# An encoder layer on eight cores: the opening's first operations in another order, the convolutions' odd transform added by TensorE, the last expert pairs summed by TensorE, and the first expert's gather ahead of the other picks

## The chip, the cores and the metric

The kernel is one launch on the eight cores of one Trainium2 chip. The metric is the device time in microseconds (us) of the slowest core. PE is TensorE, DVE is VectorE, ACT is ScalarE, POOL is GpSimd and SP is the engine that only issues transfers.

## The reference

One encoder layer for 512 tokens of width 2048, cut to what matters here:

```python
h   = layer_norm(x)
q, k, v, hy = split(h @ w_in)                      # 2048 -> 1024 + 256 + 256 + 3072
attn = windowed_gqa(q, k, v, rel_bias, sink)       # band of 128 tokens
# filters: two sine layers over the positions, then w3, a decay, a norm over taps, an rfft
hid = sin(fr1 * (z @ w1 + b1)); hid = sin(fr2 * (hid @ w2 + b2))
kf  = rfft(two_sided((hid @ w3) * decay / sum_of_abs))
v, x1, x2 = split(short_conv(hy))
for o, gate in enumerate((x1, x2)):                # two long convolutions
    v = gate * (irfft(rfft(v, n=2 * L) * kf[:, o], n=2 * L)[:L] + v * hy_bias[o])
h = layer_norm(alpha * h + group_rms_norm(concat(attn, v)) @ w_out)
# per token and head (8): the 16 best of 128 x 128 key pairs
s1, s2 = query halves @ subkeys;  e, g = top16(s1 + s2), softmax
out = sum over 8 x 16 picks of  g * gelu(U[e] . h) * V[e]
h = layer_norm(alpha * h + out)
```

## The kernel before

**Work split.** Heads and channels are shared out to the cores for the projection; from the mixing on each core owns 64 tokens. With two halves of the heads on the 128 partitions, a partition has 64 picks: each pick is a row of U and a row of V, 16 KB together.

**The opening** (`opening_stage`). Every engine walks one list, `opening_tasks()`, and takes the tasks that are its own: layer norm of x in four blocks of 128 tokens (statistics L611), the filter network ("hidden": product L501 or L505, six VectorE operations of `sine_argument` from L585 to L592, the sine on ScalarE L707), GpSimd's sums and differences of w3 ("w3"), the "taps" products (L524, L526), their scale, the products with w3's mixes and the filters' spectra (L557). Since the list sets the order on every engine, moving a task moves it on all of them. `keep_clock` (L272) runs products of idle columns, two passes for each of its count.

**The projection** multiplies the normed rows by w_in. Each weight block is split into high and low parts (L141 ScalarE, L147 VectorE), with three products (L323 to L325).

**The convolutions** (`LongConvs`). They are 16 pieces: 2 convolutions, 4 blocks of 256 columns, 2 halves of the frequencies. A piece is the transform of the even tokens and of the odd tokens, four products each (`transform_half`, L767), into two pairs of PSUM banks. ScalarE copies the even pair to SBUF (L1341), VectorE forms even + odd and even - odd (`fold`, L1347 and L1348), multiplies by the filter's spectrum (L1359 to L1365), GpSimd combines (L1380 to L1388), TensorE transforms back (L1333) and VectorE gates (L1372). `STEPS` is TensorE's order, `READS` VectorE's.

**Own tokens** (`Mixing`). Of the second convolution only the core's tokens are transformed back, in two halves (`back`, L1439), gated, normed, turned (L1477) and multiplied by w_out (L1515). `SecondNorm` and `Routing` follow: queries (L1688), key scores, and per head group VectorE's best 8, next 8, the pairs and their rows of U and V (L1749 to L1812), eight picks of the first group at a time.

**SP's queue** holds the loads in program order. Four loads wait for the last convolution piece (`u_ready` 16), the next two for the first own product, others for later steps; so a wait holds back every load behind it.

**The experts** (`Experts`). GpSimd gathers 60 picks as pairs of rows, 2 MB each (L1902), into seven places in turn; the first gather waits for the first eight picks. VectorE takes the dot with h (L1944), ScalarE the gelu and the gate (L1968, L1971), VectorE adds weight times row (L1994) into one of two sums. The U rows of the last four picks are gathered early, their V rows last, the very last in four quarters. TensorE folds the two head halves at the end: the first sum (L2024), two of the last V rows (L2029), the second sum (L2034). The final norm takes statistics (L234) of the first two quarters, then of the other two.

## Time and profile before

| quantity | value |
|---|---|
| median of three runs | 987.39 us (986.99 to 1002.63) |
| the profiled execution | 985.43 us; span of its slowest core 983.9 us |
| spans of the cores | 970.3 to 983.9 us, mean granted clock 0.791 to 0.798 |
| busy shares of the span | PE 56%, DVE 68%, ACT 27%, POOL 23% |
| moved by DMA | 238.55 MB, mean 242 GB/s |
| the chain that ended last | DMA 32%, PE 13%, DVE 6% of the span |

The shares are means over stages with different limits, so the stages are to be read one by one: opening to 134 us, projection to 431, convolutions to about 515, own tokens, norm and picks to 571, gathers to 967, and the tail.

### The profile page before, as it was taken

How to read it: one execution, taken by the hardware profiler on the slowest of the kernel's cores; microseconds unless marked ns; L12 is line 12 of the kernel's file. 1: busy time of each engine (PE TensorE's matmuls, PEld its weight loads, DVE VectorE, ACT ScalarE, POOL GpSimd, SP SyncE). 2: the span in 40 equal slices, each digit the busy share in tenths (PEclk: the TensorE clock that was granted, in tenths of full speed). 3: DMA queues.
4: the chain of work that ended last, by engine and by line, in shares of the span. 5: the costliest groups of instructions: out<-in, count | busy, mean ns of one | idle time of the engine just before them, and what ended most of it. 6: DMA issues, size and time to landing. Idle time of an engine off the chain costs nothing.

```text
span 983.9 us, 9803 instructions; the slowest of 8 cores (970.3 to 983.9 us)
## 1 busy us (share of the span) xinstructions
PE 548.1 (56%) x2836; PEld 432.5 (44%) x2836; DVE 671.7 (68%) x964; ACT 262.3 (27%) x491; POOL 230.1 (23%) x180
## 2 busy tenths in 40 slices
PE   4788869999999998999996970000000000000004
PEld 3577658888777776788872750000000000000001
DVE  4889844655545546649784455897798779977866
ACT  1677634433433435420000221210011001100000
POOL 2355540000000000017561011351114111415410
PEclk9999999999999999999997995555555555555556
DMA  8646358554445336559459779999999999999994
GB/s 208 161 140 181 125 157 234 176 170 153 141 135 170 102 113 180 163 171 352 162 172 334 272 248 335 335 345 338 345 347 337 345 338 344 333 350 345 343 341 156
DMA packets 40969, 238.55 MB, mean 242 GB/s; under 512 B 5449, under 2 KB 10889, under 8 KB 28628
## 3 DMA queue, kind: packets, MB, share of 16 engines
q0 software_dynamic: 9968, 134.22, 39.6%
q1 hardware_dynamic: 30948, 103.70, 33.3%
q8 instruction: 24, 0.39, 0.2%
q14 instruction: 29, 0.24, 0.1%
HBM read 227.95 MB, written 9.96 MB: 242 GB/s over the span
## 4 chain that ended last, share of the span: by engine, by line
DMA 32%; PE 13%; DVE 6%; issue 4%; ACT 0%; DVEq 0%; POOL 0%; POOLq 0%; ACTq 0%
DMA expert_pair_work<-peer_uv,picks 15%; DMA expert_pair_w_out<-peer_uv,picks 7%; DMA expert_pair_x<-peer_uv,picks 6%; PE banks L767 4%; DMA expert_pair_v<-peer_uv,picks 3%; PE banks L1333 3%; DVE expert_sums L1994 3%; PE banks L1515 1%; PE banks L1688 1%; PE banks L272 0%; DVE products L1361 0%; PE banks L2029 0%; PE banks L2024 0%; PE banks L1611 0%; PE banks L1439 0%
## 5 line engine op out<-in xcount | busy, mean ns | idle before, releaser
L272 PE MATMUL banks<-ones_sb 128*128 128x128 f32 x122 | 17.8, 308 | 325.0 <-DVE expert_sums L1994 323.3
L272 PEld LDWEIGHTS banks<-ones_sb 128*128 128x128 f32 x122 | 16.7, 220 | 328.0 <-issue 328.0
L147 DVE TENSOR_TENSOR in_w_split<-raw_weights,in_w_split 128x1024 fp32r<-128x1024 f32 x86 | 101.8, 1222 | 39.8 <-ACT in_w_split L141 39.6
L323 PE MATMUL banks<-h0T_split,in_w_split 128*128 128x512 f32 (+1 forms) x320 | 121.4, 379 | 11.1 <-DVE in_w_split L147 9.3
L325 PE MATMUL banks<-h0T_split,in_w_split 128*128 128x512 f32 (+1 forms) x320 | 120.8, 378 | 0.0
L324 PE MATMUL banks<-h0T_split,in_w_split 128*128 128x512 f32 (+1 forms) x320 | 120.8, 377 | 0.0
L141 ACT ACTIVATE in_w_split<-raw_weights 128x1024 fp32r<-128x1024 f32 x88 | 89.2, 1053 | 38.1 <-DMA raw_weights<-w_in 31.8
L1380 POOL TENSOR_TENSOR products<-products,imaginary_part 128x512 f32<-128x512 f32 x15 | 19.1, 1272 | 317.1 <-DVE products L1361 317.1
L1944 DVE SCALAR_TENSOR_TENSOR expert_pair_work<-expert_pair_work,h 128x2048 f32<-128x2048 f32 x27 | 61.9, 2291 | 36.2 <-DMA expert_pair_work<-peer_uv,picks 36.2
L1968 ACT ACTIVATE expert_weights<-expert_dots 128x1 f32<-128x1 f32 x60 | 12.2, 203 | 273.2 <-DVE expert_pair_work L1944 126.8
L323 PEld LDWEIGHTS banks<-h0T_split,in_w_split 128*128 128x128 f32 x320 | 61.1, 191 | 24.4 <-issue 13.8
L557 PE MATMUL banks<-taps_sum_difference,filter_dft 128*128 128x256 f32 x256 | 60.8, 384 | 8.8 <-DVE spectrum_piece L659 7.6
L325 PEld LDWEIGHTS banks<-h0T_split,in_w_split 128*128 128x128 f32 x320 | 61.1, 191 | 10.2
L324 PEld LDWEIGHTS banks<-h0T_split,in_w_split 128*128 128x128 f32 x320 | 61.0, 191 | 10.2
L1994 DVE SCALAR_TENSOR_TENSOR expert_sums<-expert_pair_work,expert_weights,expert_sums 128x2048 f32<-128x2048 f32 x27 | 63.4, 2349 | 0.7 <-ACT expert_weights L1971 0.7
L1902 POOL DMA_INDIRECT expert_pair_work<-peer_uv,picks x27 | 34.5, 1279 | 123.8 <-DVE expert_sums L1994 122.8
L1095 DVE TENSOR_TENSOR edges<-edge_taps,banks 128x7 f32<-128x7 f32 x16 | 2.6, 163 | 85.1 <-ACT conv L1194 85.1
L767 PE MATMUL banks<-v_tok,dft 128*128 128x256 f32 x256 | 56.5, 379 | 0.4 <-PEq L820 0.4
L557 PEld LDWEIGHTS banks<-taps_sum_difference,filter_dft 128*128 128x128 f32 x256 | 47.1, 190 | 18.0 <-issue 12.2
L767 PEld LDWEIGHTS banks<-v_tok,dft 128*128 128x128 f32 x256 | 48.5, 190 | 7.4 <-issue 0.8
L1944 DVE SCALAR_TENSOR_TENSOR expert_pair_w_out<-expert_pair_w_out,h 128x2048 f32<-128x2048 f32 x16 | 36.6, 2290 | 17.4 <-DMA expert_pair_w_out<-peer_uv,picks 17.4
L1902 POOL DMA_INDIRECT expert_pair_w_out<-peer_uv,picks x16 | 24.3, 1519 | 66.7 <-DVE expert_sums L1994 66.2
(304 smaller groups left out, 1197.6 us busy)
## 6 DMA issues: line engine op xcount, KB each, us to landing
raw_weights<-w_in SPq DMA_DIRECT2D x88, 512.0 KB, 5.1
spectra<-spectrum_piece SPq DMA_DIRECT2D x16, 512.0 KB, 3.3
filter_spectrum<-spectra SPq DMA_DIRECT2D x16, 512.0 KB, 6.0
h<-x SPq DMA_DIRECT2D x4, 1024.0 KB, 13.8
w_out_rows<-w_out SPq DMA_DIRECT2D x4, 1024.0 KB, 12.1
wq_in_Y<-peer_wq SPq DMA_DIRECT2D x4, 1024.0 KB, 10.5
wq_in_w_out<-peer_wq SPq DMA_DIRECT2D x4, 1024.0 KB, 16.3
w_pairs<-f_w SPq DMA_DIRECT2D x8, 256.0 KB, 7.6
```

The lines of the kernel that those rows point to most:

```text
L141: act.activation(self.part(i, 0), self.raw[:, i % RAW, :], ACT.Copy).then_inc(self.hi_ready, 1)
L147: engine.tensor_tensor(self.part(i, 1), self.raw[:, i % RAW, :], self.part(i, 0).bitcast(F32), ALU.subtract).then_inc(self.lo_ready[i % 2], 1)
L272: pe.matmul(bank[:, 0:P], ones[:, :], ones[:, :], start=True, stop=True)
L323: pe.matmul(out, hi, xs[:, 0, k, 0:cols], start=k == 0, stop=False)
L324: pe.matmul(out, hi, xs[:, 1, k, 0:cols], start=False, stop=False)
L325: mm = pe.matmul(out, lo, xs[:, 0, k, 0:cols], start=False, stop=k == KC - 1)
L557: mm = pe.matmul(piece_ps[:, i % 2, par, part * UNIT:(part + 1) * UNIT], dft[:, 2 * par + x, at:at + P], sums[:, u % 2, part, 2 * par + x, :],
L767: mm = pe.matmul(out[:, part, :], dft[:, 2 * par + x, part * 2 * P + j * P:part * 2 * P + (j + 1) * P], z_tok[:, 2 * par + x, c * UNIT:(c ...
L1333: mm = pe.matmul(out[:, b, :], self.idft[:, f, b * P:(b + 1) * P], self.Y[:, c, f % 2, f // 2, b // 2, :], start=f == 0, stop=f == 3)
L1902: pool.indirect_dma_start(self.place(n).rearrange("p x c -> p (x c)"), None, a["peer_uv"], bass.IndirectOffsetOnAxis(self.routing.picks[:, ...
L1944: return dve.scalar_tensor_tensor(row, row, 1.0, self.h1[:, :], ALU.mult, ALU.mult, accum_out=self.dots[:, n:n + 1]).then_inc(self.dotted, 1)
L1994: dve.scalar_tensor_tensor(sums, self.place(n)[:, 1, :], self.weights[:, n:n + 1], sums, ALU.mult, ALU.add).then_inc(self.summed, 1)
```

## The change

Four things. (1) The opening's list: the filter network's two products and sines first, statistics of x later, the bias product behind the taps; GpSimd's first two mixes wait for the sine arguments; w3 is loaded ahead of x; ScalarE's Sine table is loaded at the start; TensorE runs idle columns from the start. (2) A piece's odd half is accumulated by TensorE on the even half in the same banks, once ScalarE has copied the even half (doubled); VectorE's fold is then one subtraction. The first own product moves ahead of the last two pieces, and parts of the own tokens' work between VectorE's last pieces. (3) The first pick is made from the best key of each half, ahead of the next eight, and the first gather waits for it alone. (4) One sum in place of two; the last four pairs and the last four V rows are weighted and summed by TensorE, in the order of quarters 0, 2, 1, 3.

```diff
-    tasks = [("hidden", 0)] + stats(0) + [("w3", 0), ("w3", 1), ("hidden", 1), ("hidden_parts", 0), ("bias", 0)]
-    tasks += [("taps", m) for m in range(TT)] + [("abs", 0), ("abs", 1)]
+    first = stats(0)
+    tasks = [("hidden", 0), ("w3", 0), ("hidden", 1), first[0], ("hidden_parts", 0), ("w3", 1), first[1], ("taps", 0),
+             first[2], ("taps", 1), first[3], ("taps", 2), ("taps", 3), ("abs", 0), ("bias", 0), ("abs", 1)]
...
+            load_w3(0)
             load_x(0)
-            load_w3(0)
...
-            pe.wait_ge(landed, 16 * N_NET)
+            pe.wait_ge(idle_set, 1)
+            keep_clock(pe, turn_ps, idle, 7)
+            pe.wait_ge(positions_landed, 32)
                         pe.matmul(misc_ps[0:NFILT, :], w1s[:, :], z[:, :], start=True, stop=True).then_inc(misc_ready, 1)
+                        keep_clock(pe, turn_ps, idle, 20)
+                        pe.wait_ge(landed, 16 * N_NET)
                         pe.wait_ge(sines, 1)
                         pe.matmul(misc_ps[:, :], w2s[:, :], hidden[0:NFILT, :], start=True, stop=True
                                   ).then_inc(misc_ready, 1)
-                        pe.wait_ge(constants_landed, 48)
-                        keep_clock(pe, turn_ps, consts["ones"], 30)
+                        keep_clock(pe, turn_ps, idle, 14)
...
+                    if i < 2:
+                        pool.wait_ge(reduced, i + 1)
+            act.wait_ge(eps_set, 1)
+            act.activation(std[:, 0:1], eps[:, :], ACT.Sin)
...
+                           z_tok[:, 2 * par + x, c * UNIT:(c + 1) * UNIT], start=first and part == 0 and x == 0,
+                           stop=x == 1, skip_group_check=True)
+    STEPS += [("piece", 12), ("piece", 13), ("own", 0), ("piece", 14), ("piece", 15)]
...
+        if par == 0:
+            if m >= self.NP:
+                pe.wait_ge(self.gated, 4 * (c + 1))
+        else:
+            pe.wait_ge(self.even_kept, m + 1)
+        transform_half(pe, self.banks("piece", m)[:, 0:2, :], self.dft, self.z_tok, c, j, par, first=par == 0
+                       ).then_inc(self.u_ready if par else self.even_ready, 1)
+    def tensor(self, pe, own_back):
+        pe.sem_inc(self.even_ready, 1)
+        pe.sem_inc(self.u_ready, 1)
+        last = None
+        for step, (kind, i) in enumerate(self.STEPS):
+            if step == 0:
+                continue
+            if kind == "piece":
+                self.bank_free(pe, step)
+                self.half_piece(pe, i, 0)
+            if last is not None:
+                self.half_piece(pe, last, 1)
+            last = i if kind == "piece" else None
+            if kind != "piece":
+                self.bank_free(pe, step)
+                (self.back if kind == "back" else own_back)(pe, i)
+        self.half_piece(pe, last, 1)
...
-        act.wait_ge(self.u_ready, m + 1)
+        act.wait_ge(self.even_ready, m + 1)
         if m >= 2:
             act.wait_ge(self.folded, m - 1)
-        act.activation(self.even[:, m % 2, :, :], self.banks("piece", m)[:, 0:2, :], ACT.Copy).then_inc(self.even_kept, 1)
+        act.activation(self.even[:, m % 2, :, :], self.banks("piece", m)[:, 0:2, :], ACT.Copy,
+                       scale=1.0 if m == 0 else 2.0).then_inc(self.even_kept, 1)
     def fold(self, dve, m):
         even, out = self.even[:, m % 2], self.banks("piece", m)
         plus, minus = out[:, 0:2, :], out[:, 2:4, :]
         dve.wait_ge(self.even_kept, m + 1)
-        dve.tensor_tensor(plus, even, minus, ALU.add)
-        dve.tensor_tensor(minus, even, minus, ALU.subtract).then_inc(self.folded, 1)
+        dve.wait_ge(self.u_ready, m + 1)
+        if m == 0:
+            dve.tensor_tensor(plus, even, minus, ALU.add)
+            dve.tensor_tensor(minus, even, minus, ALU.subtract).then_inc(self.folded, 1)
+        else:
+            dve.tensor_tensor(minus, even, plus, ALU.subtract).then_inc(self.folded, 1)
...
+        pe.wait_ge(self.convs.y_ready, LongConvs.NP + 4 * c + 3)
+        for f in (0, 2, 1, 3):
+            if f == 1:
+                pe.wait_ge(self.convs.y_ready, LongConvs.NP + 4 * c + 4)
...
+        if g == 0:
+            link(last)
+            self.first_pick(dve, link)
+        link(dve.tensor_copy(first, self.best_i[:, 0, :, 0]))
+        dve.scalar_tensor_tensor(self.picks[:, 0:1], self.part_f[:, 0, 0:1], float(NKEYS), self.part_f[:, 1, 0:1],
+                                 ALU.mult, ALU.add).then_inc(self.first_picked, 1)
...
-        if n in (0, 8):
+        if n == 0:
+            pool.wait_ge(self.routing.first_picked, 1)
+        elif n in (1, 8):
             pool.wait_ge(self.routing.picked, n // 8 + 1)
...
+        if n >= self.LATE:
+            act.wait_ge(self.weighted, n + 1)
+            act.activation(self.pair_weights[:, n - self.LATE, :], self.consts["fold"][:, 0:OWN], ACT.Identity,
+                           scale=self.weights[:, n:n + 1]).then_inc(self.pairs_ready, 1)
...
+    def add_on_tensor(self, pe, row, x, q, last=False):
+        return pe.matmul(self.result(q), self.pair_weights[:, x, :], row[:, q * 512:(q + 1) * 512], start=False, stop=last)
+        keep_clock(pe, self.acc[:, 0, :], self.consts["ones"], 6)
+        pe.wait_ge(self.summed, self.LATE)
+        for q in self.QUARTERS:
+            pe.matmul(self.result(q), fold, self.out[:, q * 512:(q + 1) * 512], start=True, stop=False)
+        for n in range(self.LATE, self.PAIRS):
+            keep_clock(pe, self.acc[:, 0, :], self.consts["ones"], 4)
+            pe.wait_ge(self.pairs_ready, n - self.LATE + 1)
+            for q in self.QUARTERS:
+                self.add_on_tensor(pe, self.place(n)[:, 1, :], n - self.LATE, q)
+        pe.wait_ge(self.last_pairs_ready, 1)
+        for x in range(3):
+            pe.wait_ge(self.v_landed[x], 16)
+            for q in self.QUARTERS:
+                self.add_on_tensor(pe, self.last_v(x), self.PAIRS - self.LATE + x, q)
+        for q in self.QUARTERS:
+            pe.wait_ge(self.quarter_landed[q], 16)
+            self.add_on_tensor(pe, self.last_v(3), self.PAIRS - self.LATE + 3, q, last=True).then_inc(self.folded, 1)
...
-            dve.wait_ge(self.folded, 3 + x)
+            dve.wait_ge(self.folded, 2 * x + 2)
...
+            for k in range(2):
+                mixing.product(pe, k)
             mixing.back(pe, 1)
-            for k in range(3):
-                mixing.product(pe, k)
+            mixing.product(pe, 2)
...
             mixing.gate(dve, link, 0)
+            convs.multiply(dve, 14)
+            mixing.normalise(dve, link, 0)
+            convs.imaginary(dve, 15)
+            mixing.weigh(dve, 0)
+            convs.real(dve, 15)
             dve.wait_ge(convs.y_ready, 2 * LongConvs.NP - 1)
             convs.combine(dve, 2 * LongConvs.NP - 1)
-            mixing.normalise(dve, link, 0)
-            mixing.weigh(dve, 0)
             mixing.gate(dve, link, 1)
...
-                experts.add(dve, n - 1)
-            experts.add(dve, Experts.PAIRS - 1)
-            experts.add_last(dve)
```

In the rows below, an engine's instructions stand in its order, with the semaphores each waits for. The semaphores of late stages reuse the numbers of early ones, and are printed under the early names.

TensorE at the start, before: L501 and L505 are the filter network's products, L272 idle columns, L512 the bias, L524 and L526 the taps.

```order
L501 MATMUL banks<-posT_sb,w_sb 64x512 [waits filter_net_landed]
L505 MATMUL banks<-filter_hidden,w_sb 128x512 [waits sines_ready]
L272 MATMUL banks<-ones_sb 128x128 [waits constants_landed]
L272 MATMUL banks<-ones_sb 128x128 x29
L512 MATMUL banks<-bucket_onehot_sb,rel_bias_sb 8x512 [waits bias_tables_landed,sines_ready]
L524 MATMUL banks<-w_hi,hidden_parts 128x512 [waits hidden_split_ready,w3_split_ready]
L526 MATMUL banks<-w_lo,hidden_parts 128x512
L524 MATMUL banks<-w_hi,hidden_parts 128x512
```

TensorE at the start, with the change (L507, L513, L531 and L533 are the same products):

```order
L272 MATMUL banks<-idle_columns 128x128 [waits idle_columns_set]
L272 MATMUL banks<-idle_columns 128x128 x6
L507 MATMUL banks<-posT_sb,w_sb 64x512 [waits positions_landed]
L272 MATMUL banks<-idle_columns 128x128 x20
L513 MATMUL banks<-filter_hidden,w_sb 128x512 [waits filter_net_landed,sines_ready]
L272 MATMUL banks<-idle_columns 128x128 x14
L531 MATMUL banks<-w_hi,hidden_parts 128x512 [waits hidden_split_ready,w3_split_ready]
L533 MATMUL banks<-w_lo,hidden_parts 128x512
L531 MATMUL banks<-w_hi,hidden_parts 128x512
L533 MATMUL banks<-w_lo,hidden_parts 128x512
L531 MATMUL banks<-w_hi,hidden_parts 128x512 [waits taps_decayed]
```

The idle columns moved ahead of the products and between them, and the bias product went from before the taps to behind them.

TensorE at the end of the convolutions, before: L767 transforms, L1439 is the first own product, L1499 attention's, L1477 the own tokens' turn.

```order
L767 MATMUL banks<-v_tok,dft 128x256 [waits real_products_ready,convolution_gated]
L767 MATMUL banks<-v_tok,dft 128x256 x7
L767 MATMUL banks<-v_tok,dft 128x256 [waits convolution_gated]
L767 MATMUL banks<-v_tok,dft 128x256 x7
L1439 MATMUL banks<-output_spectrum,idft 32x256 [waits real_products_ready,output_spectrum_ready]
L1439 MATMUL banks<-output_spectrum,idft 32x256 x15
L1499 MATMUL banks<-attn_out_halves,fold_sb 64x512 [waits real_products_ready]
L1499 MATMUL banks<-attn_out_halves,fold_sb 64x512 x3
L1477 MATMUL banks<-ident_sb,own_gated 128x128 [waits own_normed]
L1477 MATMUL banks<-ident_sb,own_gated 128x128
```

And with the change (L781, L1493 the same):

```order
L781 MATMUL banks<-v_tok,dft 128x256 [waits input_even_kept]
L781 MATMUL banks<-v_tok,dft 128x256 x3
L781 MATMUL banks<-v_tok,dft 128x256 [waits input_even_kept]
L781 MATMUL banks<-v_tok,dft 128x256 x3
L1493 MATMUL banks<-output_spectrum,idft 32x256 [waits real_products_ready,output_spectrum_ready]
L1493 MATMUL banks<-output_spectrum,idft 32x256 x7
L1493 MATMUL banks<-output_spectrum,idft 32x256 [waits output_spectrum_ready]
L1493 MATMUL banks<-output_spectrum,idft 32x256 x7
L781 MATMUL banks<-v_tok,dft 128x256 [waits convolution_gated]
L781 MATMUL banks<-v_tok,dft 128x256 x3
L781 MATMUL banks<-v_tok,dft 128x256 [waits real_products_ready,convolution_gated]
L781 MATMUL banks<-v_tok,dft 128x256 x3
```

Each half piece is now four products with a wait of its own, and the first own product stands between the pieces.

TensorE at the tail, before:

```order
L272 MATMUL banks<-ones_sb 128x128 [waits w3_sum_difference_ready]
L272 MATMUL banks<-ones_sb 128x128 x3
L2024 MATMUL banks<-expert_sums,fold_sb 64x512 [waits w3_sum_difference_ready]
L2024 MATMUL banks<-expert_sums,fold_sb 64x512 x3
L2029 MATMUL banks<-expert_pair_x_4146,expert_pair_weights 64x512 [waits w3_landed1,norm0_cols_landed]
L2029 MATMUL banks<-expert_pair_x_4146,expert_pair_weights 64x512 x3
L2029 MATMUL banks<-expert_pair_work_4147,expert_pair_weights 64x512 [waits decay_landed3]
L2029 MATMUL banks<-expert_pair_work_4147,expert_pair_weights 64x512 x3
L2034 MATMUL banks<-expert_sums,fold_sb 64x512 [waits w3_landed2] x4
```

With the change, from the last of the four pairs to the end; w_out, x and work are places for gathered rows:

```order
L272 MATMUL banks<-ones_sb 128x128 x4
L2073 MATMUL banks<-expert_pair_w_out_4172,expert_pair_weights 64x512 [waits bias_tables_landed]
L2073 MATMUL banks<-expert_pair_w_out_4172,expert_pair_weights 64x512 x3
L2073 MATMUL banks<-expert_pair_x_4166,expert_pair_weights 64x512 [waits idle_columns_set,decay_landed1]
L2073 MATMUL banks<-expert_pair_x_4166,expert_pair_weights 64x512 x3
L2073 MATMUL banks<-expert_pair_x_4166,expert_pair_weights 64x512 [waits decay_landed0]
L2073 MATMUL banks<-expert_pair_x_4166,expert_pair_weights 64x512 x3
L2073 MATMUL banks<-expert_pair_work_4167,expert_pair_weights 64x512 [waits w3_sum_difference_ready]
L2073 MATMUL banks<-expert_pair_work_4167,expert_pair_weights 64x512 x3
L2073 MATMUL banks<-expert_pair_work_4167,expert_pair_weights 64x512 [waits filter_net_landed]
L2073 MATMUL banks<-expert_pair_work_4167,expert_pair_weights 64x512 [waits x_landed2]
L2073 MATMUL banks<-expert_pair_work_4167,expert_pair_weights 64x512 [waits x_landed3]
```

All weighting and summing of the last rows has moved into TensorE's products; the last quarters have a wait each.

## Rows read from the trace of the kernel before

**Rows 1.** the page's 40 slices of the span, busy tenths of the DMA engines.

```profile
DMA  8646358554445336559459779999999999999994
```

**Rows 2.** busy time by stage (length, PE, PEld, DVE, ACT, POOL, clock, DMA share, GB/s).

```profile
431.00:500.00 69.00, 68.67 (x318) 60.26 (x319) 57.34 (x88) 8.54 (x14) 44.67 (x36) 1.00 0.66 229
...
571.00:967.00 396.00, 23.35 (x154) 14.60 (x151) 310.82 (x321) 46.55 (x148) 101.48 (x70) 0.52 0.99 341
```

**Rows 3.** the same view around the gathers: shares of the DMA engines.

```profile
560.00:565.00 5.00, 5.00 (x78) 4.35 (x76) 3.97 (x21) 3.42 (x5) 0.00 (x0) 1.00 0.03 11
...
570.00:572.00 2.00, 2.00 (x22) 1.30 (x19) 1.58 (x6) 0.00 (x0) 1.53 (x2) 1.00 0.30 74
...
967.00:968.00 1.00, 1.00 (x4) 0.29 (x3) 1.00 (x1) 0.00 (x0) 0.00 (x0) 0.50 0.28 111
```

**Rows 4.** the timeline of the opening: start us, us, engine, line, operation.

```profile
6.67 0.80 DVE L585 TENSOR_SCALAR sin_arg<-banks,filter_cols 64x512 f32<-64x512 f32 x1 [5.48 <-PE banks L501]
...
10.71 1.28 ACT L707 ACT_TABLE_LOAD   x1 [10.71 <-DVE sin_arg L592]
...
11.83 2.47 DVE L611 BATCH_NORM_STATS2 norm_stats<-h 128x6 f32<-128x512 f32 x4 [1.20 <-DMA h<-x]
...
12.78 2.04 PE L505 MATMUL banks<-filter_hidden,w_sb 64*128 64x512 f32 x2 [6.22 <-ACT filter_hidden L707]
...
14.93 0.81 DVE L585 TENSOR_SCALAR sin_arg<-banks,filter_cols 128x512 f32<-128x512 f32 x1 [0.27 <-PE banks L505]
...
16.48 8.62 PE L272 MATMUL banks<-ones_sb 128*128 128x128 f32 x60 [1.66 <-DMA fold_sb<-fold]
...
19.81 0.76 DVE L592 TENSOR_SCALAR sin_arg<-sin_arg 128x512 f32<-128x512 f32 x1
...
25.98 0.51 PE L524 MATMUL banks<-w_hi,hidden_parts 128*128 128x512 f32 x1
...
26.16 0.68 DVE L606 TENSOR_TENSOR bias_rows_sb<-banks,band_mask_sb 8x512 f32<-8x512 f32 x1 [3.12 <-PE banks L512]
```

**Rows 5.** VectorE's groups: count, then busy us, mean ns, idle before.

```profile
L1348 DVE TENSOR_TENSOR banks<-input_even,banks 128x512 f32<-128x512 f32 x16 | 11.0, 689 | 0.0
```

**Rows 6.** the timeline of the last convolution pieces.

```profile
497.19 13.98 PE L767 MATMUL banks<-v_tok,dft 128*128 128x256 f32 x64
...
500.95 0.60 ACT L1341 ACTIVATE input_even<-banks 128x512 f32<-128x512 f32 x1 [9.76 <-PE banks L767]
...
511.09 1.93 PE L1439 MATMUL banks<-output_spectrum,idft 128*32 128x256 f32 x32
...
511.24 0.33 SPq L2138 DMA_DIRECT2D w_out_rows_dft<-w_out  x1
```

**Rows 7.** the chain that ended last, at the own tokens: start us, us.

```profile
524.17 0.66 PE banks L1477 x2
...
524.83 3.57 PE banks L1439 x32
...
528.40 5.41 PE banks L1515 x24
```

**Rows 8.** the timeline at the first pick and its gather.

```profile
561.34 0.28 DVE L1752 FIND_INDEX8 best_i<-best,key_scores 128x8 uint32<-128x128 f32 x1
...
568.81 1.11 POOL L1902 DMA_INDIRECT expert_pair_x<-peer_uv,picks  x1 [49.71 <-DVE picks L1812]
```

**Rows 9.** the timeline of the tail.

```profile
959.03 2.29 DVE L1944 SCALAR_TENSOR_TENSOR expert_pair_w_out<-expert_pair_w_out,h 128x2048 f32<-128x2048 f32 x1 [1.33 <-DMA expert_pair_w_out<-peer_uv,picks]
...
963.74 3.69 PE L2024 MATMUL banks<-expert_sums,fold_sb 128*64 128x512 f32 x8 [3.85 <-DVE expert_sums L1994]
...
973.87 1.30 DVE L234 BATCH_NORM_STATS2 norm_stats<-banks 128x6 f32<-128x512 f32 x2 [2.44 <-PE banks L2034]
```

**Rows 10.** the chain that ended last, at TensorE's last sums.

```profile
971.71 1.76 PE banks L2034 x8
```

**Rows 11.** busy time in a window in which TensorE does nothing.

```profile
515.00:520.00 5.00, 0.00 (x0) 0.00 (x0) 4.61 (x7) 0.00 (x0) 3.75 (x3) 0.84 0.98 306
```

126 lines of the change are left out of this document (47 added, 79 removed).

## The prediction

> **What bounds the kernel now.** I read the page's slices first [rows 1]: the DMA row is mixed until about 560 us and stands at 9 from then to the end. So the kernel has two halves with different limits. The windows by stage [rows 2] give the split: up to 500 us TensorE is the bound (68.67 of 69 us busy in the convolutions, at the full clock); from 571 to 967 us the 16 DMA engines are 0.99 busy at 341 GB/s, while VectorE is busy 311 of 396 us. The gather stage can therefore only start earlier, not run faster. The reader is to see three places in which time can be won: ahead of TensorE's bound work (the opening), in the hole between the last weight load and the first gathered byte, and behind the last gathered byte.
>
> The hole is in the DMA windows [rows 3]: the share is 0.03 in 560 to 565 us, so the loads end at about 560.2, and 0.30 in 570 to 572, so gathered data flow from about 571.4. That is 11.2 us of idle DMA. The gathers then need 396 us, up to 967.3 (share 0.28 in the last window). Behind that stand 16.6 us of tail.
>
> **The opening.** Its head is one chain [rows 4]. First argument pass: 6.67 to 10.71, 4.0 us. Then ScalarE loads its Sine table, 1.28. Then TensorE's second product, cold, 2.04. VectorE begins the second pass at 14.93 and ends it at 20.57 (the last operation starts at 19.81 and takes 0.76): 5.6 us for the same six operations, with GpSimd's weight mixing beside them. The first tap product starts at 25.98, because TensorE runs 60 passes of idle columns from 16.48 for 8.62 us and then the bias product.
> - The table goes to the start, where ScalarE has nothing to do: 1.28 off.
> - Seven idle products now precede the first product. They are 14 passes; at the mean of the 60 (0.144 us) 2.0 us, so from a clear in the first 1.5 us they end near 3.5, well ahead of the 6.67 at which VectorE takes the first product; that time I leave. Twenty more follow it; 40 passes take 5.7 us and lie beside the 4.0 us pass and the sine. If they raise the clock, the second product takes about 1.0 in place of 2.04, as every product here halves with the clock: 1.0 off. Nothing off is the other end; I take 1.0.
> - GpSimd's first two mixes wait for the arguments and no longer run beside the whole second pass: between 0 and 1.6 off. I take the full 1.6, as the first pass had the same operations and took 4.0.
> - That moves the second argument up by 3.9 us. The first tap gains more, because the 14 idle products (28 passes, 4.0 us) end before the split is ready, and the bias product stands behind the taps: with the split at 19.1 the tap starts at 19.3, 6.7 us sooner.
> - Of these, VectorE gives back three statistics (2.47 us for four, so 1.85) and the bias sum (0.68), now between the first tap and the first scale: 2.5.
>
> Net **4.2 us**, bounds 1.3 (the table alone) and 6.7 (the moved work fits in VectorE's waits). The loop behind it waits for engines far more than for loads, which are issued in the first 20 us in both kernels, so I carry it to the end.
>
> **The convolutions.** One VectorE add per piece goes (the mean of that group is 689 ns, 15 of 16 pieces keep one fold operation) [rows 5]. TensorE's work stays: the last four pieces take 13.98 us, so 1.75 a half piece [rows 6]. New is a wait: the odd half may start only when ScalarE has copied the even half. The copy takes 0.60 and began 0.3 behind the piece; with the way back about 1.0 to 1.2. The next even half (1.75) is issued ahead of the odd half and covers it. Only once do I find the copy late by its own wait, for VectorE's fold two pieces back, 0.5 us at piece 5.
>
> TensorE's order changes at the end: the first own product (1.93 at full clock) now precedes the last two pieces. The last piece so ends at 511.1 + 1.9 + 0.4, near 513.4, **2.25 us later**. That matters, for the sync queue waits there for the last piece before it issues the last-but-one group of weights (511.24 in the trace), and from there on 15 loads of 1 MB keep the DMA engines full until 560.2. So the weights end 2.25 us later, at 562.4.
>
> **From the last piece to the gather.** The path through the own tokens gets shorter. After VectorE's last combine these stood in a row and now run ahead of it [rows 7]: the first half's turn (0.66), half of the own product (of 3.57 us at half clock, 1.8), and two of three products (of 5.41 us, 3.6, if the first ones were no longer than their wait). I count 5 to 6 us of path, and about 1 more for the twelve idle passes taken out around the second norm.
>
> The pick: the first indices are known at 561.62 (561.34 and 0.28), and the first gather issues at 568.81 behind eight finished picks [rows 8]. Two small operations (0.6) and the same 0.9 to GpSimd put it at 563.1, 5.7 sooner in the old frame. So the path offers some 12 us. The weights don't: their end at 562.4 is the earliest time from which gathers have the engines alone. The old hole of 11.2 closes, less the 2.25: **9.0 us**. The path needs only 3.3 us of its 6 or 7 for that, since the first gather's 2 MB (6.1 us at 341 GB/s) bridge the time until the second. The lower bound is 5.7 (the pick alone), the upper 11.2 (weights not later).
>
> **The tail.** Now [rows 9, 10]: the last pair's dot starts at 959.03 and takes 2.29. VectorE's sums, then TensorE's first fold at 963.74, at half clock (3.69 for 8 passes; 1.76 for 8 at the end, at full clock), bring TensorE's end to 973.5, 6.2 behind the last byte. After the change the last dot ends at 961.3 as before, ScalarE makes the weight by 962.4, and TensorE owes 20 products of 512 columns. At the full clock one is two passes, 0.44, so 8.8: 971.2. At half clock for the first five or so, 973.4. TensorE has idle columns and the three earlier pairs to do before, one pair about every 6 us, of which products (1.8) and idle columns (8 passes, near 1) fill some 2.6, so its gaps stay near 3.4 us. In 515 to 520, where TensorE does nothing for 5 us, the mean granted clock is 0.84, between 1.0 (2.4 GHz) and 0.5 (1.2 GHz), so it fell only within that stretch [rows 11]. That is close; I take the full clock: 2.3. The order of quarters lets the first row statistic run ahead of the last product: half of 1.30, 0.65. Sum **2.9 us**, bounds 0.7 (half clock, the statistic alone) and 5.7 (TensorE waits only for the last byte).
>
> **Sum.** 4.2 + 9.0 + 2.9 = 16.1 off the profiled execution's 985.43 (span 983.9), 969.3. The median of the runs shown is 987.39, 1.96 above it, so 971.3; I say **971 us**, 1.7% faster. About 2% is what a measurement of this kernel can tell from no change, so this counts as within.
>
> **A rule against it.** [rows 2] show TensorE at clock 1.00 over the whole convolution stage, without gaps. The Trainium skill ("TensorE: Matmul & The Clock Gate", section "A second HAM failure mode: psum-queue depth-cycling") tells of a kernel whose TensorE paused so often between groups of products, as it cycled through PSUM banks, that its clock swung between half and full. By that rule the 15 new waits could do the same here and the time would be the first rival's. The trace so far shows no pause in this stage, and a wait covered by 1.75 us of work leaves none; so I keep the full clock.
>
> **Rivals.**
> - *The clock falls in the convolutions.* Decides if the odd halves do wait. Price: the own product takes 1.93 at full and 3.57 at half clock, a factor 1.85, on the 82 us from 431 to 513: up to 70 us, 1041 us. Slower than before from 19 us of work at half clock on. Against it: the cover above, and a clock that outlives the start of 5 idle us [rows 11]. Chance 0.03.
> - *The copies are not covered.* Each piece then shows 0.5 to 1.0 us, 15 times, 7 to 15 us, and as the last piece moves, so do the weights: 978 to 986. The same times come out if the opening's gain drowns in the loop behind it and the tail stays at half clock. For it: the fold two pieces back is already once late. Chance 0.23.
> - *All three at the good end.* The opening's moved work is covered, the last loads catch up, TensorE waits for the last byte: 6.7 + 11.2 + 5.7 = 23.6, 963.8. For it: VectorE has waits in the opening's first unit. Chance 0.20 for under 967.6.
> - The forecast, 967.6 to 977: 0.54.
>
> The range 963 to 981 holds the forecast, most of the good end, and the lighter half of uncovered copies. Faster by over 2%: 0.20; slower by over 2%: 0.03; within: 0.77.
>
> **What would show it.** The first tap at 19 to 20 us and the first scale about 4 us sooner; products of the projection 4 us sooner. In the convolutions TensorE near 100% with clock 1.00, and the last piece 82 us behind their start (now 79.8). No DMA window under 0.9 between the weights and the gathers, and a first gather issued ahead of the first eight picks. From last byte to end 13.6 us in place of 16.6. Wrong would be: a hole that stays (then the path, not the weights, sets the start), pauses ahead of odd halves, a granted clock of 0.5 in the last fold, or a loop in the opening whose pace eats the 4 us.

## The result, and the profile after

The changed kernel takes **978.9 us** (median; 977.67 to 980.99) beside 987.19 us (986.87 to 1002.63) for the kernel before. The ratio is 0.9915, 95% interval 0.9889 to 0.9941: 0.9% faster, 8.3 us where 16.1 were forecast. The time lies in the range, and within 2% as said, but above the forecast's own 967.6 to 977. On a second chip (`changed_again`, below) it was 971.8 beside 983.8, ratio 0.9883 (0.9832 to 0.9933), 12.0 us. Some executions of every kernel are slower, with a lower granted clock on half or all of the chip; the times and means in the experiments leave these out, and on the third chip, where cores 0 to 3 showed it each time, cores 4 to 7 alone are compared.

The profiled execution took 980.99 us. From the page of the changed kernel: the span, and the row of its 40 slices that answers to [rows 1].

```profile
span 979.4 us, 9994 instructions; the slowest of 8 cores (961.3 to 979.4 us)
...
DMA  7646358655445336659549979999999999999994
```

The view by core (span, then mean granted clock) shows why one core is not enough.

```profile
core 5: 961.3 us, clock 0.803
core 6: 979.4 us, clock 0.799
core 7: 968.2 us, clock 0.801
```

Six of the eight cores end within 7 us of each other, at 964.7 to 971.5; core 6 ends 8 us after the next and so sets the time alone. The mean span of the eight fell from 979.0 to 968.8 us, 10.2; the slowest fell by 4.5 only. The prediction's terms, worked out core by core from the two traces (start before to start after, or length before to length after):

| stretch (us) | predicted | mean of 8 cores | slowest (core 1 before, core 6 after) |
|---|---|---|---|
| first tap product starts | -6.7 | 26.5 to 19.5 | 25.98 to 19.18 |
| first scale of x starts | -4.2 | 33.6 to 28.7 | 33.1 to 28.4 |
| first wide product starts | -4.2 | 136.1 to 133.8 | 134.3 to 134.5 |
| convolutions start | -4.2 | 423.7 to 422.5 | 426.8 to 424.0 |
| their start to the last piece | +2.25 | 84.4 to 86.8 | 84.4 to 86.8 |
| their start to the last gathered byte | -9.0 | 542.1 to 534.7 | 541.7 to 540.4 |
| last byte to the end | -2.9 | 13.1 to 11.6 | 15.4 to 15.0 |

("Last byte" is the last gathered packet here, 1.2 us behind the 967.3 that the prediction estimated from a window. The convolutions start with their first transform, at 426.8 on core 1; the prediction counted from 431.3.) Busy time by stage on core 6 with the change, to be read against [rows 2]; the columns are those of that group.

```profile
424.00:500.00 76.00, 75.27 (x350) 65.77 (x349) 50.91 (x77) 10.93 (x18) 45.27 (x36) 1.00 0.66 214
...
571.00:967.00 396.00, 49.20 (x265) 28.95 (x267) 297.79 (x307) 45.99 (x149) 103.66 (x69) 0.55 0.97 334
```

TensorE still has no pause in the convolutions, at clock 1.00. From 571 us on the DMA share is now 0.97, not 0.99: on this core a hole of another kind has opened behind the first gathers.

### The profile page after: what moved, and what is told of

The parts are those of the page before. It is cut to its first block, busy times and chain, and to the rows that moved or that the text cites. A ratio compares the mean times of both kernels' runs of the same rounds, so it can differ in the third digit from the quotient of the medians.

```text
span 979.4 us, 9994 instructions; the slowest of 8 cores (961.3 to 979.4 us)
## 1 busy us (share of the span) xinstructions
PE 576.7 (59%) x2922; PEld 450.6 (46%) x2922; DVE 647.1 (66%) x942; ACT 262.4 (27%) x495; POOL 231.3 (24%) x180
## 4 chain that ended last, share of the span: by engine, by line
DMA 34%; PE 11%; DVE 5%; issue 4%; POOL 1%; DVEq 0%; ACT 0%; SPq 0%; POOLq 0%; ACTq 0%
DMA expert_pair_work<-peer_uv,picks 12%; DMA expert_pair_w_out<-peer_uv,picks 7%; DMA expert_pair_x<-peer_uv,picks 5%; DMA expert_pair_v<-peer_uv,picks 5%; PE banks L781 5%; DMA w_out_rows_dft<-peer_wq 4%; PE banks L1371 3%; DVE expert_sums L2063 3%; PE banks L1569 1%; PE banks L2073 1%; POOL expert_pair_work L1966 0%; PE banks L1493 0%; POOL expert_pair_w_out L1966 0%; DVE expert_pair_w_out L2008 0%; PE banks L1743 0%
## 5 line engine op out<-in xcount | busy, mean ns | idle before, releaser
L272 PE MATMUL banks<-ones_sb 128*128 128x128 f32 x86 | 13.5, 308 | 292.5 <-DVE expert_sums L2063 292.5
L272 PEld LDWEIGHTS banks<-ones_sb 128*128 128x128 f32 x86 | 11.8, 214 | 298.6 <-issue 298.6
L2031 ACT ACTIVATE expert_weights<-expert_dots 128x1 f32<-128x1 f32 x60 | 12.1, 202 | 263.2 <-DVE expert_pair_work L2008 118.1
L1966 POOL DMA_INDIRECT expert_pair_work<-peer_uv,picks x27 | 38.6, 1428 | 146.0 <-DVE expert_sums L2063 125.5
L563 PE MATMUL banks<-taps_sum_difference,filter_dft 128*128 128x256 f32 x256 | 65.2, 405 | 11.7 <-DVE spectrum_piece L668 11.7
L325 PEld LDWEIGHTS banks<-h0T_split,in_w_split 128*128 128x128 f32 x320 | 61.1, 191 | 10.2
L326 PEld LDWEIGHTS banks<-h0T_split,in_w_split 128*128 128x128 f32 x320 | 61.0, 191 | 10.2
L2063 DVE SCALAR_TENSOR_TENSOR expert_sums<-expert_pair_work,expert_weights,expert_sums 128x2048 f32<-128x2048 f32 x26 | 61.0, 2347 | 4.3 <-ACT expert_weights L2034 4.3
L563 PEld LDWEIGHTS banks<-taps_sum_difference,filter_dft 128*128 128x128 f32 x256 | 50.3, 202 | 22.0 <-issue 14.9
L1110 DVE TENSOR_TENSOR edges<-edge_taps,banks 128x7 f32<-128x7 f32 x16 | 2.6, 162 | 86.8 <-ACT conv L1209 86.8
L781 PE MATMUL banks<-v_tok,dft 128*128 128x256 f32 x256 | 57.0, 380 | 0.7 <-PEq L835 0.7
L781 PEld LDWEIGHTS banks<-v_tok,dft 128*128 128x128 f32 x256 | 48.4, 190 | 8.3 <-issue 1.9
L1966 POOL DMA_INDIRECT expert_pair_w_out<-peer_uv,picks x16 | 24.5, 1529 | 67.7 <-DVE expert_sums L2063 64.6
## 6 DMA issues: line engine op xcount, KB each, us to landing
wq_in_Y<-peer_wq SPq DMA_DIRECT2D x4, 1024.0 KB, 13.9
```

What stands on the lines that cost most here:

```text
L272: pe.matmul(bank[:, 0:P], ones[:, :], ones[:, :], start=True, stop=True)
L325: pe.matmul(out, hi, xs[:, 1, k, 0:cols], start=False, stop=False)
L326: mm = pe.matmul(out, lo, xs[:, 0, k, 0:cols], start=False, stop=k == KC - 1)
L563: mm = pe.matmul(piece_ps[:, i % 2, par, part * UNIT:(part + 1) * UNIT], dft[:, 2 * par + x, at:at + P], sums[:, u % 2, part, 2 * par + x, :],
L781: mm = pe.matmul(out[:, part, :], dft[:, 2 * par + x, part * 2 * P + j * P:part * 2 * P + (j + 1) * P], z_tok[:, 2 * par + x, c * UNIT:(c ...
L1966: pool.indirect_dma_start(self.place(n).rearrange("p x c -> p (x c)"), None, a["peer_uv"], bass.IndirectOffsetOnAxis(self.routing.picks[:, ...
```

## Experiments

All of them start from the changed kernel; each ratio is against the kernel before on the same chip. "Mean of the cores" is the mean span over all eight cores; it scatters less than the slowest core. "Spread" is the standard deviation over the cores.

- One chip ran `bias_first`, `late_first_gather`, `third_gather_sooner` and `tail_idle_columns`. The kernel before has a mean of 973.9 there, spread 4.8.
- A second ran `changed_again`, `bias_store_split`, `second_chunk_first` and `three_mended`. The kernel before: 976.3, spread 4.2; the changed kernel: 964.4, spread 4.7.
- A third ran the other four.

The changed kernel itself ran on the second chip alone, so on the other two a kernel is compared with those beside it.

### The changed kernel again

> The changed kernel once more, as the measure for the runs beside it, on whatever chip they share. Theory A: spans of the cores spread over 15 us or more, because on one to three cores of each execution the third gather waits for late weights; 7 to 10 us faster than the kernel before. Theory B (the spread is the chip's own): the kernel before has the same spread.

No edit. 971.8 us, mean of the cores 11.9 below before. The second group of queries ends between 555.5 and 571.2 us on the eight cores, and the idle time of the DMA engines from the last convolution piece to the last gathered byte (below: the idle sum) is 5.6 to 10.0 us. So late weights and holes are in this execution too. But the kernel before spreads over its cores nearly as much (4.2, and 4.7 here): that the change widened the spread is not shown on this chip.

### The opening: when the bias store is issued, and what it holds up

```diff
-    tasks = [..., ("w3", 1), first[1], ("taps", 0), ..., ("abs", 0), ("bias", 0), ("abs", 1)]
+    tasks = [..., ("w3", 1), first[1], ("bias", 0), ("taps", 0), ..., ("abs", 0), ("abs", 1)]
```

> The changed kernel, but the bias product and sum stand ahead of the first taps again, so that the 1 MB store of the bias rows is issued at about 21 in place of 26.6 us. Theory A (the first store of a filter spectrum queues behind that slow store, which runs at 50 GB/s to about 55 us; the fifth spectrum piece needs its buffer back and so starts at 55.4 us in both kernels, which swallowed the opening's gain): the fifth piece starts 4 to 6 us sooner, at about 50 to 51, the first wide products 2 to 4 us sooner than 134.1, and the time falls by 2 to 3 us. Theory B (the engines set the loop's pace): the first taps come 1 to 2 us later, and the time is the same or 1 us longer.

971.49 us, ratio 0.9890 (0.9871 to 0.9908). The first wide product starts at 133.0 on the mean, against 132.3 to 133.3 in the three kernels that ran beside it: no gain. The timeline of its core 1:

```profile
22.08 0.82 SPq L471 DMA_DIRECT2D bias_rows<-bias_rows_sb  x1
...
55.50 0.69 DVE L667 TENSOR_TENSOR spectrum_piece<-even_part,banks 128x512 f32<-128x512 f32 x1 [2.00 <-DMA spectra<-spectrum_piece]
```

The store of the bias is issued at 22.08, in the changed kernel at 26.57 (core 6), and VectorE still starts that spectrum piece, waiting for a DMA, at 55.5. So the time of the issue is not the limit, and the theory in that form falls: the store's packets of 2 KB run from about 32 to 53 us either way. What remains is the length of the store itself. The next kernel cuts it in four and lets three parts follow later stores.

```diff
-            sp.dma_start(bias_rows, rows[:, :].unsqueeze(1).to_broadcast([NQ, OWN, 512])).then_inc(rows_out, 16)
+            def store_bias(k):
+                n = OWN // 4
+                sp.dma_start(bias_rows[:, k * n:(k + 1) * n, :], rows[:, :].unsqueeze(1).to_broadcast([NQ, n, 512])
+                             ).then_inc(rows_out, 16)
+            store_bias(0)
...
+                    if m in (1, 2, 3):
+                        store_bias(m)
```

> The changed kernel, but the 1 MB store of the bias rows is cut into four, and the last three quarters are issued behind the second, third and fourth spectrum store. Before this, issuing the whole store 4.5 us sooner had left the fifth spectrum piece at 55 us: the store's 512 packets of 2 KB run behind the loads of x on 8 of the 16 engines, 31 to 52 us, whenever it is issued. Theory A (the first spectrum store is stuck behind these packets, and that sets the fifth piece): that store lands at about 45 in place of 54.8, the fifth piece starts at 50 to 52 in place of 55, the first wide products 2 to 4 us sooner, time 2 to 3 us less. Theory B (another limit stands right behind, so that the opening's end is fixed by later waits): fifth piece sooner, wide products within 1 us.

971.08 us, ratio 0.9874 (0.9835 to 0.9912). Against `changed_again` the same spectrum piece starts at 51.9 in place of 53.2 on the mean, the first wide product at 130.7 in place of 132.7, the convolutions at 417.8 in place of 420.4. Core 1's timeline:

```profile
45.45 0.45 SPq L473 DMA_DIRECT2D bias_rows<-bias_rows_sb  x1
...
52.49 0.67 DVE L674 TENSOR_TENSOR spectrum_piece<-even_part,banks 128x512 f32<-128x512 f32 x1
...
54.21 0.46 SPq L473 DMA_DIRECT2D bias_rows<-bias_rows_sb  x1
```

No core waits at this piece now, and the first four pieces take 12.5 us again, as in the kernel before (14.9 on the mean in the changed kernel's first trace). The long store did hold the loop up, and was worth 2.0 to 2.7 us of the opening. The mean of the cores is 2.5 lower, the measured time 0.7: within its uncertainty.

### The hole between the weights and the gathers

Core 6 of the changed kernel, timeline from the first gather to the third (GpSimd's gathers are L1966, the products with the query weights L1743, ScalarE's reading of the second group's queries L1789):

```profile
555.03 1.11 POOL L1966 DMA_INDIRECT expert_pair_x<-peer_uv,picks  x1 [38.17 <-DVE picks L1857]
...
564.49 5.56 PE L1743 MATMUL banks<-more_w_out_rows,h_turned 128*64 128x256 f32 x32 [7.33 <-DMA more_w_out_rows<-peer_wq]
...
573.83 2.41 PE L1743 MATMUL banks<-w_out_rows_dft,h_turned 128*64 128x256 f32 x16 [3.77 <-DMA w_out_rows_dft<-peer_wq]
...
577.01 2.67 POOL L1966 DMA_INDIRECT expert_pair_work<-peer_uv,picks  x1 [14.89 <-PE banks L1743]
...
591.80 0.38 ACT L1789 ACTIVATE queries<-banks 128x256 f32<-128x256 f32 x1 [15.02 <-PE banks L1755]
```

And the windows of the same core; the last two columns are the DMA share and GB/s.

```profile
572.00:574.00 2.00, 0.17 (x2) 0.20 (x4) 0.00 (x0) 1.75 (x3) 0.00 (x0) 1.00 0.82 291
574.00:576.00 2.00, 2.00 (x17) 1.50 (x16) 0.00 (x0) 0.00 (x0) 0.00 (x0) 0.79 0.12 49
576.00:578.00 2.00, 2.00 (x12) 1.48 (x10) 1.42 (x1) 0.38 (x1) 0.99 (x1) 0.50 0.00 0
578.00:580.00 2.00, 2.00 (x18) 1.53 (x16) 2.00 (x3) 0.00 (x0) 1.70 (x2) 0.85 0.00 0
580.00:584.00 4.00, 4.00 (x42) 3.18 (x39) 1.14 (x1) 0.00 (x0) 2.89 (x2) 1.00 0.89 291
```

To be seen: the first gather goes out at 555.03, 18.8 us before the last weights that TensorE waits for are there. Then TensorE waits for weights twice, 7.33 and 3.77 us, and GpSimd waits 14.89 us for TensorE, because the third gather lands in a place that still holds weights. When those two are through, nothing is queued: from 574 to 580 the DMA engines stand still. On core 5, 18 us faster, the third gather left at 559.12:

```profile
559.12 1.01 POOL L1966 DMA_INDIRECT expert_pair_work<-peer_uv,picks  x1 [1.42 <-PE banks L1743]
```

Who takes the bandwidth is in the DMA view of core 6, 555 to 573 us (queue: packets, MB, share of the engines); q0 carries the gathers, q1 the loads.

```profile
q0 software_dynamic: 250, 3.83, 61.4%
q1 hardware_dynamic: 338, 2.38, 38.5%
```

The last 2.38 MB of loads took some 18 us, at 38.5% of the engines; at the 341 GB/s of [rows 2] they need 7. Three kernels test this. The first gives the first gather its old wait for eight picks:

```diff
-        if n == 0:
-            pool.wait_ge(self.routing.first_picked, 1)
-        elif n in (1, 8):
+        if n in (0, 8):
```

> The changed kernel, but the first gather again waits for the first eight picks. Theory A (the early gather shares the DMA engines with the last weight loads; on a core whose loads run late these then land up to 16 us later, the query products of the second head group wait for them, and the third gather waits for those products): on such a core the weights land by about 565 in place of 573.7 us, the third gather goes out by about 568 in place of 577, and its span falls by 5 to 7 us, to about 973. Cores whose loads end early lose the head start: 3 to 5 us longer. So the spans come closer together, mean up by about 2, time of the slowest core 972 to 976. Theory B (my prediction: the early gather is worth its 5.7 us on the slowest core too): every core is 4 to 6 us longer, about 984.

971.8 us, ratio 0.9912 (0.9881 to 0.9943). Weights end 51.0 us behind the last piece (53.0 to 54.7 in the three kernels beside it, which have the early gather), the first gather issues 50.9 behind it (45.1), and the spread over the cores is 3.2 (4.6 and 4.1 in `bias_first` and `tail_idle_columns`). But the idle sum is 10.4 us on the mean, 7.5 to 8.3 in the kernels beside it, and the mean of the cores is 966.7, beside 962.8 in those two. Its core 0, the gather in the timeline and the window around it:

```profile
557.06 1.11 POOL L1964 DMA_INDIRECT expert_pair_x<-peer_uv,picks  x1 [44.39 <-DVE picks L1879]
```

```profile
556.00:558.00 2.00, 2.00 (x22) 1.61 (x20) 1.58 (x7) 0.00 (x0) 0.94 (x1) 1.00 0.07 29
```

The old hole is back, ahead of the gathers. So the early gather is worth some 4 us on the mean core and adds to the spread: it pulls in two directions.

The second frees the third gather's place when the third block of the query weights has been used, instead of the whole group of blocks:

```diff
+            if g == 1 and i == 2:
+                mm.then_inc(self.places_used, 1)
...
-            pool.wait_ge(self.routing.used, 2)
+            if n == 2:
+                pool.wait_ge(self.routing.places_used, 1)
+            else:
+                pool.wait_ge(self.routing.used, 2)
```

> The changed kernel, but the third gather waits only for the three weight blocks whose room it needs or that come before it, not for the fourth, which lands last; the fourth gather waits as before. Theory A (on the slowest core the engines idle 6.6 us because this gather waits for the fourth block): there the third gather goes out at about 571 in place of 577, the idle stretch shrinks to 1 us or less, that core's span falls by about 6 us, and the time becomes 971 to 974. Cores with early weights do not move. Theory B (the idle stretch comes from ScalarE, which waits 15 us for the second head group's scores and holds back the weights of pairs 1 and 2): the stretch moves but stays as long, time within 1 us of 979.

967.8 us, ratio 0.9843 (0.9783 to 0.9904), spread 2.9, mean of the cores 962.4. Core 5, its slowest, in the timeline and then in windows:

```profile
562.42 6.60 PE L1744 MATMUL banks<-more_w_out_rows,h_turned 128*64 128x256 f32 x32 [6.45 <-DMA more_w_out_rows<-peer_wq]
...
569.80 1.61 POOL L1972 DMA_INDIRECT expert_pair_work<-peer_uv,picks  x1 [8.87 <-PE banks L1744]
...
571.30 3.23 PE L1744 MATMUL banks<-w_out_rows_dft,h_turned 128*64 128x256 f32 x16 [2.28 <-DMA w_out_rows_dft<-peer_wq]
```

```profile
574.00:576.00 2.00, 2.00 (x16) 1.47 (x14) 1.04 (x1) 0.38 (x1) 0.69 (x1) 0.70 1.06 369
576.00:578.00 2.00, 2.00 (x22) 1.58 (x19) 2.00 (x3) 0.00 (x0) 2.00 (x1) 1.00 0.97 344
```

TensorE waits for the weights as on core 6 above, but the third gather leaves ahead of the last block, and the windows that were empty are full. The third kernel loads the weights of the second group ahead of the four of the fourth group, so that nothing that is needed later stands before them in the queue:

```diff
+            sp.wait_ge(mixing.out_ready, 2)
+            load_wq(5, 6, 7)
             for k in range(4):
                 sp.wait_ge(mixing.product_done, k + 1)
                 load_wq(12 + k)
-            sp.wait_ge(mixing.out_ready, 2)
-            load_wq(5, 6, 7)
```

> The changed kernel, but the weights of the second head group's query chunk are issued ahead of those of the fourth, which so land last. Theory A (the slow cores wait for the second chunk's weights, queued behind 4 MB that nothing needs yet and slowed to half the rate by the early gather): the second chunk ends by 565 on every core, the third gather never waits for it, the idle stretch of the slowest core is gone, spans within 10 us of each other, time 4 to 7 us less than the changed kernel. Theory B (the rate, not the order, is what the early gather takes): the wait moves to the scores of the second group, which follow the last chunk on TensorE, and the time is the same.

970.4 us, ratio 0.9868 (0.9819 to 0.9917). The group's products end at 557.7 to 563.1 on all cores (555.5 to 571.2 with the order unchanged), the spread is 3.0, and the mean of the cores stays at 964.2 (964.4). Core 4, its third gather in the timeline and a window behind it:

```profile
561.51 1.04 POOL L1966 DMA_INDIRECT expert_pair_work<-peer_uv,picks  x1 [1.00 <-PE banks L1743]
```

```profile
572.00:574.00 2.00, 2.00 (x22) 1.35 (x20) 0.38 (x1) 0.01 (x1) 0.00 (x0) 1.00 1.06 352
```

Two different edits thus remove the wait and with it the slow cores' hole. Over all cores: in `bias_first`, `tail_idle_columns`, `changed_again` and `bias_store_split`, 15 of 32 cores have a stretch of 1.0 to 5.5 us behind the first gathers with the engines under half busy, and on each the third gather is late; in the two kernels here none has. That settles the mechanism. What is left is small: on core 5 above 1.5 us are missing later, at 596, and the idle sum changes little on the mean (7.7 beside 7.5 and 8.3; 6.6 beside 7.2 and 7.4). So neither moves the mean of the cores much: the cores without the hole had nothing to win.

### The tail

```diff
-            keep_clock(pe, self.acc[:, 0, :], self.consts["ones"], 4)
+            keep_clock(pe, self.acc[:, 0, :], self.consts["ones"], 10)
```

> The changed kernel, but 20 idle passes in place of 8 ahead of each of the last four pairs' products. Theory A (on the slowest core TensorE had paused 3.46 us before the last pair, its clock fell to half, and its 20 last products ended 5.8 us behind the last byte): the clock stays full on every core, from last byte to end takes 11 us everywhere, in place of 15.0 on the slowest; time down by 2 to 4 us where such a core sets it, mean of the cores down by 0.5 to 1. Theory B (the tail is bound by the last bytes, or the idle passes delay the products): no change, or up to 1 us longer.

970.08 us, ratio 0.9871 (0.9817 to 0.9926). The tails (last gathered byte to the end) are 10.7 to 11.5 us on seven cores and 13.4 on one, 11.2 on the mean, beside 12.2 in `bias_first` and 11.7 in `third_gather_sooner`: twelve more idle passes ahead of each pair help, but do not keep the clock everywhere.

The next kernel takes the tail of the kernel before (two sums, VectorE adds, two rows weighted by TensorE) and the rest of the change. It ran on the third chip, as `odd_half_apart`, `own_product_late` and `four_mended` did; the kernel before has a mean span of 986.4 there.

```diff
-        self.out = sums.sb("expert_sums", [P, D])
-        self.pair_weights = sums.sb("expert_pair_weights", [P, PICKS - self.LATE, OWN])
+        self.out = sums.sb("expert_sums", [P, 2, D])
+        self.pair_weights = small.sb("expert_pair_weights", [P, len(self.ON_TENSOR), OWN])
...
+    def add_last(self, dve):
...
                 experts.dot(dve, n)
+                experts.add(dve, n - 1)
+            experts.add(dve, Experts.PAIRS - 1)
+            experts.add_last(dve)
```

> The changed kernel, but the last pairs and the end are summed as before: two sums by VectorE up to the last pair, TensorE folds them and weights two of the four last V rows. Theory A (the summing on TensorE takes work from behind the last byte, and its size depends on the clock that TensorE is granted there): from last byte to end 12 to 15 us on each core, in place of 10.8 to 13.7 us; mean of the cores 1 to 2 us up, time 1 to 3 us up against the changed kernel. Theory B (the last bytes and the norm alone set the tail): no change.

Mean span 976.2. Its tails are 13.9, 12.5, 14.7 and 12.2 us, mean 13.3, against 11.2 and 11.4 in `odd_half_apart` and `own_product_late`, which have the new tail. Its core 5:

```profile
949.22 3.69 PE L2093 MATMUL banks<-expert_sums,fold_sb 128*64 128x512 f32 x8 [4.25 <-DVE expert_sums L2063]
...
956.82 2.25 PE L2103 MATMUL banks<-expert_sums,fold_sb 128*64 128x512 f32 x8
```

TensorE waits for VectorE's sum and starts it at half clock, as in [rows 9, 10]. The sums on TensorE are worth 2.0 to 2.2 us of the tail; the mean spans of the three kernels, each with another part of the change undone, differ by less than 1 us.

### The convolutions and the own tokens

```diff
-            pe.wait_ge(self.even_kept, m + 1)
-        transform_half(pe, self.banks("piece", m)[:, 0:2, :], self.dft, self.z_tok, c, j, par, first=par == 0
+        transform_half(pe, self.banks("piece", m)[:, 2 * par:2 * par + 2, :], self.dft, self.z_tok, c, j, par
...
+        dve.tensor_tensor(plus, even, minus, ALU.add)
+        dve.tensor_tensor(minus, even, minus, ALU.subtract).then_inc(self.folded, 1)
```

> The changed kernel, but the odd half of every piece goes to banks of its own again, without the wait for ScalarE's copy, and VectorE forms sum and difference in two operations; the order of the steps stays. Theory A (TensorE bounds this stage; the wait is covered and the saved VectorE operation lies beside TensorE's work): from first to last convolution product 86.8 us as now or up to 0.3 less, the first query product 0.5 to 1.5 us later, time within 1 us. Theory B (the saved operations are what shortened the way from the last piece to the first query product by 6.6 us): that way is 4 us or more longer again and the time 3 to 5 us up.

Mean span 975.7, against 976.2 and 975.4 beside it: nothing that can be measured. The last piece to the first query product takes 32.5 us on cores 4 to 7, 31.3 in `tail_as_before`. The mean granted clock from 424 to 500 us was 0.87 on core 5 of both kernels, with the waits for the copies and without them, so the stage's own length there proves little, and the waits are not what lowered it.

The last of the group puts the first own product back behind the last piece, and the own tokens' work back behind VectorE's last pieces:

```diff
-    STEPS += [("piece", 12), ("piece", 13), ("own", 0), ("piece", 14), ("piece", 15)]
+    STEPS += [("piece", 12), ("piece", 13), ("piece", 14), ("piece", 15), ("own", 0)]
...
-            for k in range(2):
-                mixing.product(pe, k)
             mixing.back(pe, 1)
-            mixing.product(pe, 2)
+            for k in range(3):
+                mixing.product(pe, k)
```

> The changed kernel, but the first half's own product stands behind the last piece again, and VectorE's and TensorE's work on the own tokens in the order of before; odd halves, first gather and tail stay as changed. Theory A (the move took 5 to 6 us off the way to the first pick at the price of 1.9 us for the last piece): last piece 1.9 to 2.4 us sooner, first query product 4 to 5 us later, first gather 4 to 5 us later; the weights then land without the gather beside them, so slow cores gain what fast ones lose: spread of the cores smaller, mean 1 to 3 us up. Theory B (the last piece starts the weight loads, and these set the gathers): mean 2 us down.

Beside `tail_as_before`: convolutions 1.8 us shorter (95.2, 97.0), the path from the last piece to the first query product 4.4 longer (35.7, 31.3), the first gather 4.8 later behind the last piece, the weights 6.1 earlier (48.2, 54.3; 52.5 in `odd_half_apart`). The mean span is 975.4, within 1 us of the others. On core 5 the own product's second half stands behind VectorE at half clock again:

```profile
512.02 2.31 PE L1492 MATMUL banks<-output_spectrum,idft 128*32 128x256 f32 x32
...
523.16 3.64 PE L1492 MATMUL banks<-output_spectrum,idft 128*32 128x256 f32 x32
...
562.48 1.11 POOL L1965 DMA_INDIRECT expert_pair_x<-peer_uv,picks  x1 [44.37 <-DVE picks L1856]
```

The reordering makes the path some 4 us shorter and the weights 4 to 6 us later; alone it is worth nothing.

### Several mended at once

`three_mended` has the split bias store, the second group first and ten idle products.

> The changed kernel with three things mended at once: the bias store cut into four, the second chunk's weights issued first, and 20 idle passes ahead of each of the last four pairs. If the three causes are right and independent, their gains add: 2 to 3, 4 to 7 and 1 to 3 us, so 7 to 12 us below the changed kernel beside it, and 15 to 20 us below the kernel before. If one of them only hid another, less than 5 us.

968.2 us, ratio 0.9832 (0.9782 to 0.9881); mean of the cores 962.8, 1.6 below `changed_again`. The parts do not add up. One of its two slowest cores, 6, the products of the last of the four pairs in the timeline and the windows there:

```profile
948.50 3.59 PE L2080 MATMUL banks<-expert_pair_w_out,expert_pair_weights 128*64 128x512 f32 x8 [2.17 <-ACT expert_pair_weights L2046]
```

```profile
948.00:950.00 2.00, 1.50 (x4) 0.54 (x6) 0.00 (x0) 1.83 (x3) 0.00 (x0) 0.66 1.00 420
950.00:952.00 2.00, 2.00 (x8) 0.78 (x6) 0.00 (x0) 0.00 (x0) 0.00 (x0) 0.50 0.94 383
```

A pause of 2.17 us still lost the clock ahead of the last products.

`four_mended` joins the split store, the sooner third gather, fourteen idle products, and the second half of ScalarE's pair weights moved to a later pick:

```diff
-            tiles = {1: 1, 4: 2, 6: 3}
+            tiles = {3: 1, 4: 2, 6: 3}
```

> The changed kernel with four things mended: the third gather waits for three weight blocks in place of four, the bias store is cut into four, 28 idle passes precede each of the last four pairs, and ScalarE takes the second group's scores behind the weights of pairs 1 and 2. Theory A (the causes are separate): idle time of the DMA engines from last piece to last byte 5 to 8 us on every core, clock full in all tails, spans 955 to 967 with a mean 4 to 6 us below the changed kernel; time 16 to 20 us below the kernel before. Theory B (weights at half rate and slow projections set the slowest core anyway): 11 to 13 us below the kernel before, as the changed kernel alone.

Mean span of cores 4 to 7 971.0, 4.4 to 5.2 below the three beside it and 15.4 below before. Windows of core 4, the slowest of the four, where its third gather leaves at 571.05:

```profile
572.00:574.00 2.00, 1.30 (x12) 1.11 (x14) 0.56 (x4) 1.16 (x1) 0.00 (x0) 0.95 0.95 344
576.00:578.00 2.00, 2.00 (x16) 1.49 (x14) 2.00 (x1) 0.00 (x0) 1.88 (x1) 0.70 0.97 319
```

No hole is left there. Core 4's tail is still 13.9 us, behind a pause of 1.98 us. Of these versions `three_mended` and `third_gather_sooner` beat the kernel before by 1.6 to 1.7%; that any beats the changed kernel by more than a few us is not shown by the intervals.

## Why the prediction was right, and where it was not

**The range held and the forecast did not.** 978.9 lies in the second rival's 978 to 986 (chance 0.23). Its first reason, copies that are not covered, did not come. Its second did, on core 6: the opening's gain drowned in the loop behind it, and the tail stood at half clock. Three of the prediction's signs of being wrong are there: a hole that stays (on core 6), half clock ahead of the end, and a loop that eats the opening's gain. That the time still fell into the range owes something to the width of the range.

**Where the sum fell short.** On the mean of the cores 10.2 us came off, not 16.1: 1.2 in place of 4.2 up to the convolutions, 7.5 in place of 9.0 from there to the last byte, 1.5 in place of 2.9 in the tail. A step that the prediction did not write down adds to this: whose time the sum is. "16.1 off the profiled execution's 985.43" takes terms worked out on core 1 of before off that core's time, but the time is that of the last core. The medians fell by 8.3, the slowest core of the profiled executions by 4.5 (970.3 to 983.9 before, 961.3 to 979.4 after). On the second chip the time fell as much as the mean (12.0, 11.9), so how much the slowest core loses beside the mean differs from chip to chip.

**The opening.** The head came as worked out: the first tap 6.9 us sooner on the mean (forecast 6.7), the first scale 4.8 (4.2), and the second product took 1.09 us on core 6 in place of 2.04. One price is missing from the sum: on core 6 the granted clock was 1.00 up to TensorE's pause ahead of the taps (busy 0.35 of 3 us) and half behind it, as the windows there show, so that the taps' products took 0.59 to 0.70 us on the mean in place of 0.40 to 0.47.

```profile
15.00:18.00 3.00, 0.35 (x4) 0.16 (x2) 2.08 (x4) 1.12 (x2) 1.16 (x2) 1.00 1.03 314
...
20.00:24.00 4.00, 3.91 (x8) 1.51 (x8) 3.41 (x7) 0.63 (x1) 0.38 (x1) 0.50 0.96 230
```

The step that failed is "the loop behind it waits for engines far more than for loads ... so I carry it to the end". It looked at loads and not at stores. Core 6's timeline, and a window beside the bias store:

```profile
26.57 0.82 SPq L471 DMA_DIRECT2D bias_rows<-bias_rows_sb  x1
...
39.64 4.90 SPq L489 DMA_DIRECT2D spectra<-spectrum_piece  x2
...
54.84 0.69 DVE L667 TENSOR_TENSOR spectrum_piece<-even_part,banks 128x512 f32<-128x512 f32 x1 [4.02 <-DMA spectra<-spectrum_piece]
```

```profile
34.00:38.00 4.00, 4.00 (x20) 3.52 (x19) 3.61 (x7) 3.60 (x9) 2.15 (x2) 1.00 0.46 69
```

The bias store is 1 MB, in the trace 512 packets of 2 KB, at a share of 0.46: it keeps about half of the 16 engines busy. Behind it the spectrum's first store, issued at 39.64, needed 15.1 us; the page's median for these stores is 3.6. VectorE waits for its buffer and starts the piece, the fifth, at 54.84. Before, no core waited at this piece. On the mean the first piece came 5.6 us sooner (39.0, 44.6), the fifth 3.1 (54.0, 57.1), behind a wait on seven of the eight cores. The head's gain ran into a store that did not move. The Trainium skill ("DMA: Bandwidth & Descriptors", section "Queues, rings and completion order") says that one issuing engine's copies share a ring on each DMA engine and are consumed there in ring order; 15.1 us against 3.6, gone when the store was cut, agrees. Of the 4.2 us, 2.4 were left at the first wide product and 1.2 at the convolutions. `bias_store_split` returned 2.0 and 2.7; what took the rest on the way through the projection stays open.

**The convolutions.** The term held: +2.4 us to the last piece for 2.25. TensorE's group over 425 to 512 us on core 6 (count, busy us, mean ns, idle before):

```profile
L781 PE MATMUL banks<-v_tok,dft 128*128 128x256 f32 x253 | 56.3, 380 | 0.7 <-PEq L835 0.7
...
L1392 DVE TENSOR_TENSOR banks<-input_even,banks 128x512 f32<-128x512 f32 x14 | 9.7, 690 | 13.2 <-PE banks L781 13.2
```

0.7 us of idling in the whole stage: the waits for the copies are covered, VectorE has slack ahead of its fold, and so the add that it lost was worth nothing, as `odd_half_apart` shows too. So neither the clock nor uncovered copies took time here: the clock was 1.00. The rule of the Trainium skill that was weighed ("TensorE: Matmul & The Clock Gate", section "A second HAM failure mode: psum-queue depth-cycling") speaks of a TensorE that pauses between groups of products; with 0.7 us of idling it had nothing to act on in this stage.

**The hole.** The path came as forecast: from the last piece to the first query product 32.3 us on the mean in place of 39.1, and to the first gather 45.1 in place of 58.0. The hole's own size was near on the mean: start of the convolutions to last byte 7.5 us shorter, for 9.0. From the slowest core before to the slowest after it was 1.3. The step that failed is "the path needs only 3.3 us of its 6 or 7 for that, since the first gather's 2 MB bridge the time until the second". It treated the weights' end as fixed at 562.4 and the early gather as free. The mean end was 563.4, but it ran from 555.0 (core 5) to 572.7 us (core 6), because the gather takes its share while the loads still run; and the transfer that decided was not the second gather but the third, which waits for weights to be used. The section "Queues, rings and completion order" of the Trainium skill's page "DMA: Bandwidth & Descriptors" also has each DMA engine take turns between the queues that have work for it, packet by packet; 61.4% for the gathers and 38.5% for the loads agree in kind. The two edits that let the third gather go removed the hole. Why core 6 and not core 5 got it, from starts 5 us apart, was not traced further.

**The tail.** Forecast 2.9, measured 1.5 on the mean and 2.0 to 2.2 in isolation, 0.4 from slowest core to slowest core. Core 1, on which the term was worked out, had the longest tail of before: 15.4 us, 12.0 to 14.3 on the others. The step that failed is "That is close; I take the full clock". On core 6 it went the other way, in the timeline and in the windows:

```profile
952.04 1.94 PE L2073 MATMUL banks<-expert_pair_w_out,expert_pair_weights 128*64 128x512 f32 x8 [2.96 <-ACT expert_pair_weights L2039]
...
958.53 3.68 PE L2073 MATMUL banks<-expert_pair_w_out,expert_pair_weights 128*64 128x512 f32 x8 [3.46 <-ACT expert_pair_weights L2039]
...
969.45 0.70 DVE L234 BATCH_NORM_STATS2 norm_stats<-banks 128x6 f32<-128x512 f32 x1 [12.19 <-PE banks L2073]
```

```profile
956.00:958.00 2.00, 0.00 (x0) 0.00 (x0) 1.26 (x2) 0.50 (x2) 0.00 (x0) 0.87 1.00 422
...
960.00:962.00 2.00, 2.00 (x7) 0.56 (x5) 0.00 (x0) 0.00 (x0) 0.00 (x0) 0.50 0.97 401
```

A pair earlier the clock had stood through a pause of 2.96 us. Then a pause of 3.46 us, the clock at 0.50, and TensorE works until 970.2, 5.7 us behind the last byte. On core 7 the pause was 1.62, the clock held, and TensorE waited for bytes, which is the good end of the forecast:

```profile
948.67 1.94 PE L2073 MATMUL banks<-expert_pair_w_out,expert_pair_weights 128*64 128x512 f32 x8 [1.62 <-ACT expert_pair_weights L2039]
...
954.72 4.29 PE L2073 MATMUL banks<-expert_pair_work,expert_pair_weights 128*64 128x512 f32 x16 [0.67 <-DMA expert_pair_work<-peer_uv,last_pick_rows]
```

So the gaps of "near 3.4 us" were judged rightly and the clock behind them wrongly, on the one core that counted. On the other seven the tail was 10.7 to 12.1 us.

## What to carry to other kernels

Where a time is that of the slowest of several cores, work each term out on several of them, and ask of every transfer moved ahead which transfer it slows and who waits for that one. A gain at the head of a pipelined loop holds only until the loop's next slow transfer, stores included: look for the first wait whose end the change does not move.

## What the runs showed of the hardware that was not expected

- A store of 1 MB in packets of 2 KB from 8 partitions ran for about 20 us at some 50 GB/s and a DMA share of 0.46, and a store issued 13 us behind it landed after 15.1 us in place of 3.6; with the long store cut in four it took 2.6.
- While a gather and plain loads ran together, the gathers had 61.4% of the engines and the loads 38.5%; 2.38 MB of loads took 18 us.
- Between groups of products in the tail TensorE's clock fell from 1.00 to 0.50 in pauses of 3.46 us (core 6), 2.17 us (`three_mended`) and 1.98 us (`four_mended`), and stood through 1.62 us (core 7) and through 2.96 us (core 6, one pair earlier). The length of the pause alone does not tell which.
